# Two dot products per modulation row on VectorE: from the down loop to the loop of gates and branches

### Which function is being tuned?

```python
# first block, each of two layers
gates = sigmoid(gate_in).reshape(b, s, 3, d)
merged = gates[:, :, 0] * br_a + gates[:, :, 1] * br_b + gates[:, :, 2] * br_c
x = x + rmsnorm(merged @ w_out[l], norm_mix_post[l])
...
y = (silu(causal_dwconv(ua, conv_ffn_w[l])) * ub) @ w_down[l]
x = x + rmsnorm(y, norm_ffn_post[l])

# second block, each of two layers
s_x, s_c = silu(c), silu(c_ctx)                 # two rows of 1024
mod_x = s_x @ w_mod[l] + b_mod[l]               # w_mod[l]: 1024 x 6144
mod_c = s_c @ w_mod[l] + b_mod[l]
```

### Which lines change?

The dot products leave the down loop and go to the merge loop, six units in each of its 8 iterations: one after the first low split, two after the second, two after the third and one after the fourth. MODW has two buffers in place of four. The two rows CROW are loaded, and put through Silu by ACT, ahead of the merge loop, each with an instruction and a table preload of its own. The first product's elementwise output goes to PSUM banks 6 and 7, the second's over its own input. The sums go to MODT and are copied to MODL by one more small instruction a unit. FT and FC keep one row each, and UA lies elsewhere.

```diff
+        MODT = place("MODT", [P, 2, 2])
-        MJ = [place(f"MJ{v}", [P, D], at=S0 + 3 * TA + v * D) for v in range(2)]
-        CROW = place("CROW", [P, 2, D], at=Z + KB * T)
-        MODW = [place(f"MODW{s}", [P, D], at=at) for s, at in enumerate((Z + KB * T + 2 * D, Z + KB * T + 3 * D, ZT - D, ZT + 3 * T + 8 + 2 * P))]
+        CROW = [place(f"CROW{v}", [P, D], at=at) for v, at in enumerate((ZU + 2 * KB * T + 3 * KB * TC, ZT + 3 * T + 8 + 2 * P))]
+        MODW = [place(f"MODW{s}", [P, D], at=S0 + SCR_N - (2 - s) * D) for s in range(2)]
...
         @block.gpsimd
-                if l:
-                    pool.wait_ge(mod_used, l * MOD_LAYER)
-                pool.wait_ge(units_done, (l + 1) * UNITS_1 - DOWN_UNITS * KB)
-                pool.dma_start(CROW[:].rearrange("p v n -> p (v n)"), crow.partition_broadcast(P)).then_inc(crow_in, 16)
+                pool.wait_ge(ot_done, l * (2 + HEADS) + 2)
+                for v in range(2):
+                    pool.dma_start(CROW[v][:], crow[v * D:(v + 1) * D].partition_broadcast(P)).then_inc(crow_in, 16)
                 for u in range(MOD_LAYER):
-                    if u >= 4:
-                        pool.wait_ge(mod_used, l * MOD_LAYER + u - 3)
-                    pool.dma_start(MODW[u % 4][:], modw[l * MOD_LAYER + u, :, :]).then_inc(modw_in[u % 4], 16)
+                    if u >= 2:
+                        pool.wait_ge(mod_used, l * MOD_LAYER + u - 1)
+                    pool.dma_start(MODW[u % 2][:], modw[l * MOD_LAYER + u, :, :]).then_inc(modw_in[u % 2], 16)
...
         @block.scalar, ahead of the merge loop
+                act.preload_act_table(ACT.Silu)
+                m.add("crow", 2)
+                act.wait_ge(crow_in, m.at("crow") * 16)
+                for v in range(2):
+                    A(CROW[v][:], CROW[v][:], ACT.Silu).then_inc(crow_ready, 1)
                 act.preload_act_table(ACT.Sigmoid)
...
         @block.scalar, ahead of the down loop
-                m.add("crow")
-                act.wait_ge(crow_in, m.at("crow") * 16)
-                A(CROW[:], CROW[:], ACT.Silu).then_inc(crow_ready, 1)
...
         @block.vector, merge loop
+                def modulation(u, v, s):
+                    if v == 0:
+                        m.add(f"modw{s}")
+                        dve.wait_ge(modw_in[s], m.at(f"modw{s}") * 16)
+                    dve.sem_inc(passed, 1)
+                    TTR(MODW[s][:] if v else FLAT[:, 6 * T:6 * T + D], MODW[s][:], CROW[v][:], 1.0, 0.0, ALU.mult, ALU.add, MODT[:, s, v:v + 1])
+                    if v == 1:
+                        dve.drain().then_inc(mod_used, 1)
+                        nc.vector.tensor_copy(MODL[:, u, :], MODT[:, s:s + 1, :])
+
+                dve.wait_ge(crow_ready, m.at("crow"))
-                with m.loop(dve, KB, use0=2, use1=2, units=4, hi=1, **QUAD) as i:
-                    for _ in range(4):
+                with m.loop(dve, KB, use0=2, use1=2, units=4, hi=1, modw0=3, modw1=3, **QUAD) as i:
+                    u = 0
+                    for n in range(4):
                         split_low()
+                        for _ in range((1, 2, 2, 1)[n]):
+                            for v in range(2):
+                                modulation(bass.ds(MOD_CHUNK * i + u, 1), v, u % 2)
+                            u += 1
...
         @block.vector, down loop
-                m.add("crow")
+                dve.drain()
                 for k in range(KB):
-                    for u in range(k * MOD_CHUNK, (k + 1) * MOD_CHUNK):
-                        if u % 2 == 0:
-                            split_low()
-                        if u == 0:
-                            dve.wait_ge(crow_ready, m.at("crow"))
-                        if u % 4 == 0:
-                            m.add("modw")
-                        dve.wait_ge(modw_in[u % 4], m.at("modw") * 16)
-                        dve.sem_inc(passed, 1)
-                        for v in range(2):
-                            TTR(MJ[v][:], MODW[u % 4][:], CROW[:, v, :], 1.0, 0.0, ALU.mult, ALU.add, MODL[:, u, v:v + 1])
-                        dve.drain().then_inc(mod_used, 1)
+                    for _ in range(DOWN_UNITS):
+                        split_low()
                     add_squares(k, T, y_arrived)
+                dve.drain()
```

More of the change, by code:

```diff
@@ L192, in build @@
         FLO = place("FLO", [P, FF, T], F32R, at=ZU + FF * T)
[L193 to L196, removed]
+        FT = place("FT", [P, 1, T], at=S0)
+        FC = place("FC", [P, 1, T], at=S0 + T)
+        UA = place("UA", [P, 1, T + 8], at=S0 + 2 * T)
+        assert 3 * T + 8 <= SCR_N - 2 * D
+        assert ZU + 2 * FF * T <= ZT and ZU + 2 * KB * T + 3 * KB * TC + D <= ZB
         limit = (nc.sbuf_usable_end - base0) // 4
@@ L301, in build @@
         rows_in, in2, bias_in = sem("rows_in"), sem("in2"), sem("bias_in")
-        modw_in = [sem(f"modw_in{s}") for s in range(4)]
+        modw_in = [sem(f"modw_in{s}") for s in range(2)]
         crow_in, crow_ready, mod_used = sem("crow_in"), sem("crow_ready"), sem("mod_used")
@@ L311, in build @@
         RAW_LAPS = tuple(f"lap{s}" for s in range(RAW_SLOTS))
-        MARKS = ("sum", "of", "qkh", "qks", "vh", "vs", "r", "sc", "comb", "ptl", "modw", "crow", "modu", "relu", "y", "hsq", "bias", "in2", "units", "use0", "use1", "consts", "mem", "pool", "x", "sq", "sqt", "stat", "root", "val", "hi", "lo", "pooled", "mixed",
+        MARKS = ("sum", "of", "qkh", "qks", "vh", "vs", "r", "sc", "comb", "ptl", "modw0", "modw1", "crow", "modu", "relu", "y", "hsq", "bias", "in2", "units", "use0", "use1", "consts", "mem", "pool", "x", "sq", "sqt", "stat", "root", "val", "hi", "lo", "pooled", "mixed",
                  "vt", "vtr", "roped", "s", "max", "exp", "pt", "pts", "o", "otk", "merge", "conv", "silu", "otd", "w") + RAW_LAPS
```

### What does the profiler show before the change?

How to read it: one execution, slowest core, us unless ns; L and a number is a source line. 1 busy time by engine, 2 the same in 40 slices (tenths; PEclk the granted TensorE clock), 3 DMA queues, 4 the chain that set the end, 5 groups by cost and what they waited for, 6 DMA issues and landing times.

```text
span 4537.2 us, 52592 instructions
## 1 busy us (share of the span) xinstructions
PE 4018.9 (89%) x18218; PEld 3222.4 (71%) x18218; DVE 2190.1 (48%) x3635; ACT 1654.0 (36%) x2451; POOL 52.0 (1%) x102
## 2 busy tenths in 40 slices
PE   7999988997899997999787876889999787778997
PEld 5778766875677875787466765668888576666885
DVE  4523355569642345557834555252333525655333
ACT  3323354322332234332234665332212335654222
POOL 0000000001000000001100000000000000000000
PEclk9959999999995998999898776899999888789999
DMA  3342222357220331236511000112221110112332
GB/s 116 98 44 90 88 69 70 92 171 227 69 74 19 94 96 61 74 92 194 186 55 44 0 0 0 37 37 65 60 65 60 49 54 0 16 31 68 93 93 74
DMA packets 116973, 332.11 MB, mean 73 GB/s; under 512 B 38031, under 2 KB 38799, under 8 KB 115983
## 3 DMA queue, kind: packets, MB, share of 16 engines
q1 hardware_dynamic: 82511, 266.96, 19.8%
q0 software_dynamic: 14112, 52.44, 3.8%
q10 hardware_dynamic: 20256, 11.53, 1.1%
HBM read 328.79 MB, written 6.97 MB: 74 GB/s over the span
## 4 chain that ended last, share of the span: by engine, by line
PE 73%; DVE 13%; ACT 5%; DVEq 4%; issue 4%; ACTq 1%; DMA 0%; SPq 0%
PE PS L371 10%; PE PS L373 10%; PE PS L372 10%; PE PS L634 9%; PE PS L632 9%; PE PS L631 9%; DVE MJ L1339 4%; PE PS L688 2%; PE PS L668 2%; PE PS L662 2%; DVEq L1704 2%; PE PS L513 2%; PE PS L522 2%; PE PS L421 2%; DVE PTL L1814 1%
## 5 line engine op out<-in xcount | busy, mean ns | idle before, releaser
L1349 DVE TENSOR_TENSOR WL<-RAW,WH 128x1024 fp32r<-128x1024 f32 x490 | 599.9, 1224 | 687.5 <-ACT WH L846 679.6
L846 ACT ACTIVATE WH<-RAW 128x1024 fp32r<-128x1024 f32 x490 | 517.0, 1055 | 752.6 <-PE PS L634 370.2
L371 PE MATMUL PS<-HHI,WH 128*128 128x512 f32 x1632 | 655.6, 402 | 45.4 <-DVE HLO L1386 36.2
L372 PE MATMUL PS<-HLO,WH 128*128 128x512 f32 x1632 | 652.0, 399 | 0.0
L373 PE MATMUL PS<-HHI,WL 128*128 128x512 f32 x1632 | 651.4, 399 | 0.0
L631 PE MATMUL PS<-H2HI,WH 128*128 128x512 f32 x1472 | 528.1, 359 | 46.0 <-DVE H2LO L1753 34.8
L632 PE MATMUL PS<-H2LO,WH 128*128 128x512 f32 x1472 | 502.2, 358 | 0.0
L634 PE MATMUL PS<-H2HI,WL 128*128 128x512 f32 x1472 | 437.5, 357 | 0.0
L371 PEld LDWEIGHTS PS<-HHI,WH 128*128 128x128 f32 x1632 | 309.8, 190 | 139.3 <-issue 46.4
L631 PEld LDWEIGHTS PS<-H2HI,WH 128*128 128x128 f32 x1472 | 280.5, 191 | 126.5 <-issue 40.6
L373 PEld LDWEIGHTS PS<-HHI,WL 128*128 128x128 f32 x1632 | 310.5, 190 | 76.7
(11 more groups left out here) (269 smaller groups left out, 6337.0 us busy)
## 6 DMA issues: line engine op xcount, KB each, us to landing
RAW<-in_stream SPq DMA_DIRECT2D x490, 512.0 KB, 3.5
MODW<-in_modw POOLq DMA_DIRECT2D x96, 512.0 KB, 4.4
bias_rows<-in_rpb SPq DMA_DIRECT2D x1, 4762.5 KB, 54.4
BIAS<-bias_rows ACTq DMA_DIRECT2D x20, 224.0 KB, 4.8
MEM<-in_mem ACTq DMA_DIRECT2D x3, 1024.0 KB, 5.0
X<-in_x SPq DMA_DIRECT2D x1, 2048.0 KB, 9.1
CROW<-in_crow POOLq DMA_DIRECT2D x2, 1024.0 KB, 6.0
out<-X SPq DMA_DIRECT2D x1, 2048.0 KB, 7.1
```

Of the source, the lines that this page charges most:

```text
L371: nc.tensor.matmul(out, WH[:, slot, b * P:(b + 1) * P], hi, start=start, stop=False)
L372: nc.tensor.matmul(out, WH[:, slot, b * P:(b + 1) * P], lo, start=False, stop=False)
L846: A(WH[:, d, :], RAW[:, s, :], ACT.Copy).then_inc(high_split, 1)
L1349: TT(WL[:, d, :], RAW[:, s, :], WH[:, d, :].bitcast(F32), ALU.subtract).then_inc(split_ready, 1)
```

### How long did it take before?

| what | value |
|---|---|
| time, median of 3 runs | 4532.37 us (4531.65 to 4533.87) |
| profiled execution | 4538.98 us, span 4537.2 us |
| PE busy | 4018.9 us (89%) |
| DVE busy | 2190.1 us (48%) |
| ACT busy | 1654.0 us (36%) |
| POOL busy | 52.0 us (1%) |
| mean granted clock of PE | 0.897 of full speed |

### What was expected?

The prediction took PE to bound the kernel as a whole, but DVE the down loop. Per layer 48 us lost less 37 gained, times two layers, made 22 us slower, near 4554 us; it predicted 4552 us, range 4528 to 4580.

### Did it help?

Run time went up by 1.1%.

The changed kernel takes 4583.28 us (median of 4 runs, 4570.33 to 4585.03) against 4532.27 us before, a ratio of 1.0106 with a 95% interval of 1.0087 to 1.0124: 51 us slower. Its profiled execution took 4585.03 us with a span of 4583.2 us.

What follows compares the result with a forecast made beforehand.

Steps and rivals of the forecast that it cites:

- Gain: Down loop: without dot products it runs at PE's pace, ending at 1096 in place of 1133, about 37 us a layer.
- DVE's own chain: Merge loop: four splits (4.6), six units (16.2) and the merge (5.8) make 26.6 us an iteration, over PE's 22.4.
- Wait for loads: Merge loop: with two buffers a load has 3.9 us to land but took 4.4, adding about 1 us an iteration.
- The step that failed: Merge loop: the merge frees the banks for the next iteration's second unit, so PE follows; 28.3 us an iteration expected.
- The way to a gain that the prediction named: Merge loops lose 34 us a layer against 37 gained, Silu covered: 4526 us; faster by over 0.2% had chance 0.10.
- First iteration: Merge loop's start: 5.9 us more, as in every iteration, and 1 to 2 us for the Silu ahead of the first gate.

### Why the prediction had the direction right and the size wrong

The forecast was 22 us slower by its sum, 4552 us as the likeliest time and 4580 us as the upper end. Measured were 51 us slower, 4583 us. In the merge loop DVE makes four low splits an iteration, between them six units of dot products placed one, two, two and one, and then the merge of gates and branches.

- **Main cause of the measured outcome.** Six units of dot products an iteration make DVE the merge loop's limit: from merge to merge it takes 30.5 and 30.7 us in place of 22.4, which is 57 and 58 us a layer over seven iterations and 8 more in the first, while the down loop gives back 40 and 41 us. Of the 8.1 us an iteration about 4.8 are DVE's chain of 27.2 us beyond PE's 22.4, 0.6 are waits for loads and 2.6 are a wait of DVE for PE and ACT that the prediction did not have. With the dot products left out of the changed kernel it took 4450.9 us with 22.9 us an iteration. With four units in place of six, their loads left out too and none placed between the fourth split and the merge, it took 4445.8 us with 22.6; with six in that way, 4535.7 us with 27.9. So the loss is DVE's work beyond what fits under PE's 22.4 us and the wait that follows from where this work stands, not the loads.
- **Gain, predicted 37 us a layer because without dot products the down loop runs at PE's pace: right.** The down loop fell to 124.5 us, a gain of 39.9 and 41.2 us. With the dot products left out of the kernel before and nothing else changed, its down loops fell by 37.5 and 38.8 us. About 2 us of the measured gain are a closer spacing of the matmuls (528 x 0.0044 us), which the prediction could not know.
- **DVE's own chain, predicted 26.6 us plus 0.15 us for each of six units' copies: right.** In the trace four splits take 4.6 us, six units 16.8 (2.71 to 2.89 each) and the merge 5.8, together 27.2 us, against the 27.5 that these terms make. With 1 us for the loads they add up to 28.5; the prediction wrote 28.3. The Trainium skill ("VectorE: DVE Perf Modes", "The TRN2 errata — SBUF-src ops pay a fixed extra latency per instruction") gives (N+151)/0.96 ns for a float32 add of two tensors; an estimate from that formula is 1224 ns at 1024 columns. The trace agrees with it for the low split, a subtraction of two such tensors: 1225 ns.
- **Wait for loads, predicted 1 us an iteration: about right, 0.6 us.** Two buffers had been judged by loads of 4.4 us; in the merge loop they took 3.9 us.
- **The step that failed: "the merge frees the banks for the next iteration's second unit, so PE has to follow".** PE was taken to follow and never to hold DVE up. But the ring closes: DVE's second split needs the high part, ACT's high part needs PE to end that second unit, and the unit needs the merge's third product. DVE's chain is longer than PE's work, so PE is idle for 6.0 to 7.0 us behind each of the seven merges read in a layer. It then starts again at 1.2 GHz (at the first merge: granted clock 0.52 for 3.4 us, matmuls 0.43 us apart instead of 0.23) and takes 7.3 us there for a unit of 5.6. With only one unit of dot products ahead of the second split, DVE comes back to this split 2.1 to 2.9 us too early. These 2.6 us on average are the missing term, put at nothing in the prediction: 28.3 predicted, less 0.4 for the loads, plus 2.6, make 30.5. The Trainium skill ("TensorE: Matmul & The Clock Gate", "What's actually happening") says that the array runs at half rate by default and after idle time; the trace agrees, 0.52 after 7.0 us of idle time.
- **Shown by the order alone.** With the same six units placed two, two, two and none behind the four splits, the iteration took 27.9 and 27.4 us and the kernel 4535.7 us, a ratio of 1.0001 (0.999 to 1.0011) to the kernel before. About 48 us, as much as nearly the whole measured net loss, hang on where one unit stands: between the fourth split and the merge, or ahead of the second split. PE is idle for 3.1 to 4.9 us and restarts at the lower clock there too, but DVE's extra unit fills the time. Whether the unit helps because it leaves the stretch behind the second split, as the traces say (21.0 us there with five units, 18.2 with four), or because nothing delays the merge, was not run apart. How much of the 2.6 us is the clock was not run apart either. By the trace the slow start is 1.7 of the 2.1 us at the first merge, where 8 matmuls ran slowly; later up to 12 did, which makes it an estimated 2.4 of 2.9 us, so the clock looks like the greater part.
- **The way to a gain that the prediction named**, 4526 us if loads land in time and copies and drains hide so that an iteration takes 26.6 us, was not reached even by the better order, with 27.9 and 27.4 us: the chain with its copies is 27.2 us, and DVE waits for loads there too.
- **First iteration.** From the end of attention to the first merge the sum had 5.9 us for the longer chain and 1 to 2 us for the Silu; measured were 7.9 and 7.8 us. The sum is right, in part by luck: the table load and the two Silu instructions put the first split off by 3.3 us in both layers, and from there to the merge passed 4.6 and 4.5 us more than before.

### What carries over to other kernels?

Before work is moved under an engine that seems to bound a loop, do two sums. The first is the serial work of the receiving engine in one iteration: four units were free in the merge loop (22.6 us an iteration), six were not. The second is the way round from the signal that the bounding engine waits for, through the other engines and back to the receiving engine; if the first sum says that the bounding engine will be held, its restart at the lower clock (seen here after holds of 3.1 to 7.0 us) belongs in it. Here 9.5 us passed from the merge's third product to DVE's second split, and with one unit in that stretch DVE was occupied for only 6.9 of them. Where all the work must stay, put it where the receiving engine would otherwise wait: here ahead of the second split, as in the order that was as fast as the kernel before.

### What did the runs show of the hardware that was not expected?

The distance between matmuls of 512 columns at the full granted clock is not one number. In three traces of the code before (two of the kernel itself, one without its dot products) it is 0.2333 us in the up loop; in the changed kernel and its four variants it is 0.2289 us there, with the same matmuls. The four variants ran on one chip and the two later runs of the code before on another, so for these the chip is a possible cause as well. In the changed kernel's own trace it was still 0.2333 at 120 and 180 us, and the variant without the copy went back to 0.2333 at times. Over the 1008 matmuls between the first and the last convolution of the up loop that is 4.4 us, about the size of the 3.5 and 3.8 us that each layer gained between the last merge and the down loop. So a stage that no edit touched ran 2% faster, no run took this apart, and the cause stays open.

The 7 and 13 us by which equal code differed from one execution to the next (333 to 340 us up to the last low part of the first attention, 2279 to 2293 us for the second block) are as large as several terms of the sums here. Differences of a loop's iterations within a trace were steadier than differences of the total, and the run without the copy would have been misread without them.
